# Two-layer hybrid decoder trunk on one core: a weight cast moved behind an eviction, exponentials put ahead of copies, and one row maximum moved back

## The diff under test

ScalarE no longer casts unit U_XV+3 ahead of `hi_parts(range(4))`; the next cast call, `cast_to(U_XQ + 1)` behind it, takes this unit in with U_XQ. In ScalarE's softmax loop the exponential (and the half-unit cast of steps 16 and 17) comes ahead of the copy of the transposed probabilities. VectorE no longer takes `xmax(2)` ahead of `xq_part(7)` but as the first of its loop.

```diff
@@ ScalarE
                 post_and_pre(0, 1, (U_XV + 1, U_XV + 1, U_XV + 1, U_XV + 2, U_XV + 3))
-                cast_to(U_XQ)
                 hi_parts(range(4))
                 cast_to(U_XQ + 1)
@@ ScalarE, softmax loop
                 for i in range(XEARLY, XSTEPS + 1):
-                    if 0 <= i - XLAG_T < 16:
-                        copy_xT(i - XLAG_T)
                     if i < 16:
                         xexp(i)
                     if i in (16, 17):
                         cast_halves(2 * U_XO + i - 13)
+                    if 0 <= i - XLAG_T < 16:
+                        copy_xT(i - XLAG_T)
                     if i - 1 in XPIECES:
@@ VectorE
                 for i in range(XEARLY):
                     xrecip(i)
-                xmax(XEARLY)
                 xq_part(7)
                 for i in range(XEARLY, XSTEPS + 1):
-                    if XEARLY < i < 16:
+                    if i < 16:
                         xmax(i)
```

## What the kernel has to compute

```
def cross_attention(h, m, wq, wk, wv, wo):          # 4 heads of 256
    q = (h @ wq).reshape(B, S, X_HEADS, X_HEAD_DIM)  # S = 512 tokens
    k = (m @ wk).reshape(B, M, X_HEADS, X_HEAD_DIM)  # M = 256 tokens of memory
    v = (m @ wv).reshape(B, M, X_HEADS, X_HEAD_DIM)
    s = jnp.einsum('bshd,bmhd->bhsm', q, k) * (X_HEAD_DIM ** -0.5)
    p = jax.nn.softmax(s, axis=-1)
    return jnp.einsum('bhsm,bmhd->bshd', p, v).reshape(B, S, D_MODEL) @ wo

for l in range(DEPTH):
    h = h + rms_norm(hybrid_mixer(rms_norm(h, ...), ...), ...)
    h = h + rms_norm(cross_attention(rms_norm(h, ...), rms_norm(mem, ...), ...), ...)
    h = h + rms_norm(conv_ffn(rms_norm(h, ...), ...), ...)
```

## Baseline

| | us |
|---|---|
| median of 3 runs | 1695.43 (1695.36 to 1695.93) |
| the profiled execution's own time | 1695.43 |
| its span, from the first to the last instruction | 1693.7 |
| TensorE busy in the span | 1673.4 |
| GpSimd busy | 843.6 |
| ScalarE busy | 725.2 |
| VectorE busy | 655.8 |

### Profiler output for the unedited kernel

One profiled execution on the slowest core, in us unless ns is written; L12 is line 12 of the kernel. 1 busy time (PEld: TensorE's weight loads), 2 busy tenths in 40 slices (PEclk: granted clock), 3 DMA queues, 4 the chain that ended last, 5 costly groups with the idle time before them and its releaser, 6 DMA issues.

```text
span 1693.7 us, 23241 instructions
## 1 busy us (share of the span) xinstructions
PE 1673.4 (99%) x9219; PEld 1369.9 (81%) x9219; DVE 655.8 (39%) x1421; ACT 725.2 (43%) x1385; POOL 843.6 (50%) x552
## 2 busy tenths in 40 slices
PE   8999999999999999999999999999999999999998
PEld 7888776888888888888878887768888888888886
DVE  3454565162262222311243456652532622232113
ACT  5426777363461222232353367764543522222322
POOL 4356668454434444445624467664634344443552
PEclk9999999999999999999999999999999999999999
DMA  6224111142122333232322340112412223332322
GB/s 209 92 92 138 51 26 51 63 155 81 63 76 99 99 100 100 75 124 94 110 97 87 104 139 26 26 52 87 147 65 96 91 75 100 100 99 75 101 98 75
DMA packets 101190, 154.15 MB, mean 91 GB/s; under 512 B 4396, under 2 KB 76380, under 8 KB 101084
## 3 DMA queue, kind: packets, MB, share of 16 engines
q1 hardware_dynamic: 97790, 147.09, 26.7%
q10 hardware_dynamic: 3294, 5.59, 1.0%
HBM read 150.56 MB, written 2.10 MB: 90 GB/s over the span
## 4 chain that ended last, share of the span: by engine, by line
PE 95%; DVE 2%; ACT 2%; POOL 1%; DMA 1%; issue 1%; SPq 0%; DVEq 0%; ACTq 0%
PE banks L1695 27%; PE banks L1697 26%; PE banks L1696 26%; PE banks L1965 4%; PE banks L1994 4%; PE banks L2018 4%; PE banks L1797 1%; DMA raw<-in_w_in 1%; PE banks L1725 0%; PE banks L2014 0%; DVE banks L1319 0%; DVE h L1320 0%; PE banks L2162 0%; PE banks L1714 0%; ACT proj L1067 0%
## 5 line engine op out<-in xcount | busy, mean ns | idle before, releaser
L779 POOL TENSOR_TENSOR w_lo<-raw,w_hi 128x1024 fp32r<-128x1024 f32 (+2 forms) x262 | 628.9, 2420 | 660.4 <-ACT w_hi L923 647.6
L923 ACT ACTIVATE w_hi<-raw 128x1024 fp32r<-128x1024 f32 (+2 forms) x264 | 259.8, 1028 | 643.4 <-PE banks L1697 635.5
L1695 PE MATMUL banks<-w_hi,a_lo 128*128 128x512 f32 (+1 forms) x864 | 332.4, 385 | 0.1
L1696 PE MATMUL banks<-w_lo,a_hi 128*128 128x512 f32 (+1 forms) x864 | 330.4, 382 | 0.0
L1697 PE MATMUL banks<-w_hi,a_hi 128*128 128x512 f32 (+1 forms) x864 | 330.4, 382 | 0.0
L1695 PE MATMUL banks<-a_hi,w_lo 128*128 128x512 f32 x768 | 299.9, 390 | 0.0
L1697 PE MATMUL banks<-a_hi,w_hi 128*128 128x512 f32 x768 | 299.2, 390 | 0.0
L1696 PE MATMUL banks<-a_lo,w_hi 128*128 128x512 f32 x768 | 299.1, 389 | 0.0
L1695 PEld LDWEIGHTS banks<-w_hi,a_lo 128*128 128x128 f32 x864 | 162.3, 188 | 32.8 <-issue 1.7
L1697 PEld LDWEIGHTS banks<-w_hi,a_hi 128*128 128x128 f32 x864 | 162.3, 188 | 31.2
L1696 PEld LDWEIGHTS banks<-w_lo,a_hi 128*128 128x128 f32 x864 | 162.4, 188 | 30.6
(11 more groups left out here) (270 smaller groups left out, 2442.8 us busy)
## 6 DMA issues: line engine op xcount, KB each, us to landing
raw<-in_ffn_w_up SPq DMA_DIRECT2D x44, 1024.0 KB, 5.0
raw<-in_ffn_w_down SPq DMA_DIRECT2D x20, 1024.0 KB, 4.9
raw<-in_w_in SPq DMA_DIRECT2D x19, 1024.0 KB, 5.1
raw<-in_x_wk SPq DMA_DIRECT2D x8, 1024.0 KB, 5.4
raw<-in_x_wv SPq DMA_DIRECT2D x8, 1024.0 KB, 4.9
raw<-in_x_wq SPq DMA_DIRECT2D x8, 1024.0 KB, 5.2
raw<-in_x_wo SPq DMA_DIRECT2D x8, 1024.0 KB, 5.0
raw<-in_cmp_wk SPq DMA_DIRECT2D x4, 1024.0 KB, 5.4
```

The costliest lines, as they stand in the source:

```text
L779: inc(pool.tensor_tensor(lo_half(u, half), raw_half(u, half), hi_half(u, half).bitcast(F32), ALU.subtract), lo_made, n)
L923: inc(act.activation(hi_half(u, half), raw_half(u, half), ACT.Copy), hi_made)
L1695: pe.matmul(dst, st_lo, mv_hi, start=first, stop=False)
L1696: pe.matmul(dst, st_hi, mv_lo, start=False, stop=False)
```

## On the chip

The edit cost 1.5% of the run time.

| | before | changed |
|---|---|---|
| median, us | 1695.68 (1695.36 to 1695.94, 4 runs) | 1721.53 (1721.19 to 1721.72, 4 runs) |
| profiled execution: span, us | 1693.7 | 1719.5 |
| mean granted TensorE clock | 0.999 | 0.995 |

The changed kernel is slower by 25.85 us, a ratio of 1.0152 with a 95% interval of 1.0135 to 1.0170. The range of 1710 to 1726 held it. The forecast of 1718 was 3.5 us short. The clock, which the prediction had only as a rival, accounts for the shortfall.

What follows compares the result with a forecast made beforehand. The prediction took TensorE, busy in 99% of the span, to bound the kernel, so its added waits count in full. It summed 1695.43 + 9.7 + 12.6 + 0.1 = 1717.8, say 1718 us, range 1710 to 1726.

Steps and rivals of the forecast that it cites:

- The clock: Rival: TensorE's clock falls in the long wait before U_XV+3, giving 1721 to 1724, at most 1726; chance 0.30.
- TensorE sets the end, and nothing was to be won: Whole program: TensorE busy 99%, 20.3 us idle; other engines finishing earlier bring little, TensorE waits add in full.
- the wait: Before U_XV+3, TensorE waits 4.87 us per layer for GpSimd's first low half; 9.7 us in all.
- The deadlines named as met: After U_XV+3 starts: its second low half, U_XQ's low parts and the U_XQ+1 load cause no further wait.
- the ring: Cross-attention softmax: xmax, xexp, copy_xT, xpT_rest wait in a circle; steps 1.68 or 2.45 us, 12.6 us in all.
- its bounds: Softmax loop cost of 12.6 us: bounds 2 x 3.8 (only the five short steps lose) and 2 x 8.
- the tail: Pause after the program's last matmul: the clock fell to 1.2 GHz some 4.1 us into it.
- The price of 3 us per fall: Cost of one clock fall behind the wait before U_XV+3: between 2.5 us and an upper bound of 3.7.
- the slow transposes at the start: Trace start: 8 transposes take 1.97 us, later 1.04; half pace over some 5 us loses 2.5 us.
- the rival's 1721 for one fall: Clock falling in only one layer's wait before U_XV+3 gives 1721, two falls 1724; rival's chance 0.30.
- The rule on long waits: Skill's rule, set against the forecast at the U_XV+3 wait: long waits drop the clock, the next matmul runs cold.

Runs made afterwards that it cites:

- edit 3: xmax(2) moved behind xq_part(7) on VectorE; run alone against the kernel before: 1695.90 us against 1695.95, ratio 1.0000.
- Edit 1: ScalarE's casts of weight unit U_XV+3 moved behind hi_parts(range(4)); alone against the kernel before: 1710.70 us against 1695.63, ratio 1.0088.
- e1_filled: Kernel before with the U_XV+3 casts behind hi_parts(range(4)), plus 9 zero-operand matmuls filling TensorE's wait: 1705.14 us, ratio 1.0057.
- Edit 2: ScalarE's softmax exponentials and half-unit casts put ahead of the copies; alone against the kernel before: 1707.44 us against 1695.75, ratio 1.0071.
- e2_alone: Kernel before with only ScalarE's softmax exponentials and half-unit casts ahead of the copies: 1707.44 us against 1695.75, ratio 1.0071.
- e2_no_ring: Edit 2 on the kernel before, with VectorE's loop reordered to xrecip(i-1), xmax(i+1), xpT_rest(i-3): 1700.50 us, ratio 1.0028.
- dve_order: Kernel before with only VectorE's loop reordered to xrecip(i-1), xmax(i+1), xpT_rest(i-3), ScalarE's order unchanged: 1699.41 us against 1695.47, ratio 1.0022.
- e1_half: Kernel before with only the second half of U_XV+3 cast behind hi_parts(range(4)), the first half ahead: 1702.05 us, ratio 1.0038.
- e1_alone: Kernel before with only the U_XV+3 casts moved behind hi_parts(range(4)): 1710.70 us against 1695.63, ratio 1.0088.
- after_filled: Changed kernel with 9 zero-operand matmuls in the wait before U_XV+3: 1717.34 us, ratio 1.0127 to the kernel before.

## Afterwards

### Why the prediction came out as it did

- **TensorE sets the end, and nothing was to be won.** Right: no variant is faster, and edit 3, which only rearranges VectorE, has a ratio of 1.0000.
- **Edit 1, the wait.** Right. Forecast 4.87 us per layer, 4.8 in the profile; 9.7 against 9.5 us in e1_filled. The deadlines named as met (second low half, U_XQ, the load behind it) made no wait.
- **Edit 2, the ring.** Forecast steps of 1.68 and 2.45 us, 1.67 and 2.42 in the profile; 12.6 us against 11.7 in e2_alone. The mechanism was right and the term 0.9 us too large, within its bounds. e2_no_ring shows the mechanism: the same ScalarE order without the ring costs 4.8, of which dve_order has 3.9 for another reason.
- **Edit 3.** Forecast 0.05 us per layer; some 0.1 in the trace, which the medians do not resolve.
- **The clock: the step that failed.** The sum took no fall as likeliest, "one instance, and too close to decide", and had the fall at 0.30. It fell in both layers of the profiled execution. Worth 4.2 us, this is more than the whole miss of 3.5. The prediction's own rows spoke for a fall, as 4.87 us is beyond the 4.1 of the tail, but it put the term at nothing in the sum. The falls came 2.8 and 4.0 us into the pauses. Nor is the tail's 4.1 us a mark that a wait has to pass: e1_half, where a wait of 2 us was called too short, shows a fall behind one of its two waits. The price of 3 us per fall was too high: the two falls cost 2.4 and 1.3 us, and 2.4 and 2.5 in e1_alone. The 2.5 us worked out from the slow transposes at the start was nearer. That the rival's 1721 for one fall meets the measured 1721.5 is luck: there were two falls, each cheaper, and for two it had 1724. With the ring at 11.7 the forecast would have been 1695.7 + 9.5 + 11.7 = 1716.9, which after_filled measures as 1717.3.
- **The rule on long waits.** The first matmuls behind the 4.8 us waits started 0.43 us apart instead of 0.23. The Trainium skill (page "TensorE: Matmul & The Clock Gate", section "Loop structure matters more than you think") says of a loop with a long DMA wait between its matmuls that TensorE goes cold in the wait and the next matmul runs cold. The trace agrees in both layers, here for a wait on GpSimd.

### What to carry to other kernels

Where TensorE is busy 99% of the time, look at each edit for the latest moment at which TensorE's input may come, and walk the queues from there; how much work is moved matters little. In a loop pipelined over several engines, look for a closed ring of waits and queue places: its length is the least time of a step, and a swap of two independent instructions on one engine can close it. Add to each wait of TensorE of 2 us or more, the shortest tried here, the matmuls that may run at half clock behind it: 1.3 to 2.5 us per wait of 4.8 us here. Zero-valued matmuls in the wait kept the clock.

### What the runs showed of the hardware

- The clock fell at differing moments: in the changed kernel 2.8 us into the pause of layer 0 and 4.0 us into that of layer 1, 4.1 us into the pause at the end of the kernel before, and in e1_half 0.5 us after the end of a wait of 2 us in layer 1 and not at all in layer 0. The wait of 4.8 us cost twelve slow matmuls in one layer and seven in the other. What decides the moment stays open.
- In e1_alone the clock took 5.6 us on top of 9.5 us of waiting, over half as much again. Nine float32 matmuls of 256 columns, 4.05 us of work in the trace, avoided all of it.
